# Expert gate and up products as three rounded products each, with GpSimd making part of the low halves

### Which function is being tuned?

```python
def hierarchical_moe(h, w_group, b_group, w_router, b_router, w_gate, w_up, w_down):
    ...
    gates = jnp.sum(jax.nn.one_hot(expert_ids, N_EXPERTS, dtype=jnp.float32) * w_sel[..., None], axis=2)
    y = jnp.zeros_like(h)
    for e in range(N_EXPERTS):          # 16 experts, top 2 of 4 in one of 4 groups per token
        act = jax.nn.silu(h @ w_gate[e]) * (h @ w_up[e])     # 1024 -> 512, twice
        y = y + gates[..., e:e + 1] * (act @ w_down[e])      # 512 -> 1024
    return y
```

### What was edited?

- Gate and up products become three rounded products each, as the down product was: the weights are handled in half pieces (128x2048), six halves to an expert (0 and 1 gate, 2 and 3 up, 4 and 5 down). ScalarE writes the rounded high half into one of four buffers, and the low half overwrites the float32 weights in their ring slot. The slot is released when the product of its second half is done.
- The low part is made by VectorE for halves 0 to 4 and by GpSimd for half 5, ahead of the gather of a later expert in GpSimd's order.
- The gathered rows are split into a high part (ScalarE) and a low part (VectorE). The last expert's down product is split as well.
- The norm's gain now goes into the rows when they are normalised, from a row loaded by DMA.
- The places of the rows (`pos_y`, `pos_list`) are computed on VectorE behind the first two low halves of the first expert. The first two high halves are made on ScalarE before the stage begins.
- The ring becomes six tensors, and some semaphores are merged.

The diff, cut to its core:

```diff
-        with nc.sbuf_tensor("ring_r", [P, SLOTS, PW], F32R) as ring_r:
-            pass
-        ring = sb("ring", [P, SLOTS, PW])
+        with ExitStack() as views:
+            ring_r = [views.enter_context(nc.sbuf_tensor(f"ring_r{i}", [P, PW], F32R)) for i in range(SLOTS)]
+        ring = [sb(f"ring{i}", [P, PW]) for i in range(SLOTS)]
...
-        down_r = (split_r[:, 0:PW], split_r[:, C * S + WORK:C * S + WORK + PW])
+        HB = PW // 2
+        w_hi_buf = [split_r[:, a:a + HB] for a in (C * S + WORK, C * S + WORK + HB, 0, HB)]
         actT_r = split_r[:, C * S + 9216:C * S + 11264].rearrange("p (s w n) -> p s w n", s=2, w=2)
+        xgT_r = split_r[:, C * S + 2048:C * S + 6144].rearrange("p (s w n) -> p s w n", s=2, w=2)
...
+        def half_of(l, a, j):
+            p = down_piece(l, a) if j >= 4 else expert_piece(l) + (3 * a - 1 if a else 0) + j // 2
+            r = slice(j % 2 * HB, j % 2 * HB + HB)
+            return p, ring[slot(p)][:, r], ring_r[slot(p)][:, r], w_hi_buf[(2 * a + j) % 4]
+        def nth(k, a, j):
+            if a == 0:
+                return j + 1
+            if a == E:
+                return 6 * E - 5 + j
+            return 12 * k + 6 * a + j - 1
+        def low_done(l, k, a, j):
+            if j == 5:
+                return w_lo_pool(l, 2 + 2 * k + a)
+            return e_lo(l, j + 1 if a == 0 else 5 * E if a == E else 10 * k + 5 * a + j)
...
-                released[x_:x_ + 2] = [gate_done(l, 1), gate_up(l, 1)]
+                released[x_:x_ + 2] = [e_used(l, nth(0, 0, 1)), e_used(l, nth(0, 0, 3))]
                 for i in range(1, E):
-                    released[x_ + 3 * i - 1:x_ + 3 * i + 2] = [gate_done(l, i + 1), gate_up(l, i + 1), d_lo(l, 2 * i)]
-                released[x_ + 3 * E - 1] = down(l, 2 * E)
+                    released[x_ + 3 * i - 1:x_ + 3 * i + 2] = [e_used(l, nth(0, i, j)) for j in (1, 3, 5)]
+                released[x_ + 3 * E - 1] = e_used(l, 6 * E)
...
+                def weights_low(a):
+                    _, w, lo, hi = half_of(l, a, 5)
+                    pool.wait_ge(*e_hi(l, nth(0, a, 5)))
+                    done(pool, nc.gpsimd.tensor_tensor(lo, w, hi.bitcast(F32), ALU.subtract), w_lo_pool)
                 for e in range(E):
+                    if e >= 3:
+                        weights_low(e - 2)
                     if e >= 2:
                         pool.wait_ge(*xg_tp(l, 2 * (e - 1)))
                     pool.indirect_dma_start(out=xg[:, e % 2, :], out_offset=None, in_=xn_dram[:, :],
                                             in_offset=bass.IndirectOffsetOnAxis(ap=lists[:, e:e + 1], axis=0)
                                             ).then_inc(gathered[e % 2].sem, 16)
+                for a in (E - 2, E - 1, E):
+                    weights_low(a)
...
+                def weights_high(k, a, j):
+                    p, w, _, hi = half_of(l, a, j)
+                    if j % 2 == 0:
+                        wait_piece(act, p, k)
+                    if a and j >= 4:
+                        act.wait_ge(*e_used(l, nth(k, a, j - 4) if a < E else nth(0, E - 1, j - 2)))
+                    elif a == 1:
+                        act.wait_ge(*e_used(l, nth(0, 0, j + 2 if j < 2 else j - 2)))
+                    elif a:
+                        act.wait_ge(*e_used(l, nth(k, a - 1, j + 2)))
+                    nc.scalar.activation(hi, w, ACT.Copy).then_inc(e_hi.sem, 1)
+                def rows_high(k, a, half):
+                    act.wait_ge(*xg_tp(l, 2 * (2 * k + a) + half + 1))
+                    nc.scalar.activation(xgT_r[:, a % 2, 0, 512 * half:512 * half + 512], bank[6][:, :], ACT.Copy).then_inc(xg_hi.sem, 1)
+                act.wait_ge(*xn_stored(l, 1))
+                weights_high(0, 0, 0)
+                weights_high(0, 0, 1)
                 if l + 1 < DEPTH:
                     memory_keys(l + 1)
                 nc.scalar.preload_act_table_set("silu_and_others")
-                def moe_step(k, a, gu=True, dn=True):
+                def moe_step(k, a, gu=True, dn=True, nx=True):
                     i = 2 * k + a
-                    if dn and gu:
-                        p = down_piece(l, a)
-                        wait_piece(act, p, k)
-                        if a >= 2:
-                            act.wait_ge(*down(l, 2 * i - 2))
-                        for n in range(2):
-                            r = slice(n * PW // 2, (n + 1) * PW // 2)
-                            nc.scalar.activation(down_r[0][:, r], piece(p)[:, r], ACT.Copy).then_inc(d_hi.sem, 1)
+                    if gu and dn:
+                        weights_high(k, a, 4)
+                        weights_high(k, a, 5)
+                    if gu:
+                        act.wait_ge(*e_used(l, nth(k, a, 1)))
+                        nc.scalar.activation(act_[:, a % 2, :], bank[2 * (a % 2)][:, :], ACT.Silu).then_inc(silu_done.sem, 1)
                     if dn:
                         act.wait_ge(*act_tp(l, i))
-                        o = actT_r[:, (a - 1) % 2, 0, :] if gu else actT[:, (a - 1) % 2, :]
-                        nc.scalar.activation(o, bank[7][:, :], ACT.Copy).then_inc(actT_out.sem, 1)
-                    if gu:
-                        act.wait_ge(*gate_up(l, i + 1))
-                        if a >= 2:
-                            act.wait_ge(*act_ready(l, i - 1))
-                        nc.scalar.activation(sg[:, a % 2, :], bank[2 * (a % 2)][:, :], ACT.Silu).then_inc(silu_done.sem, 1)
+                        nc.scalar.activation(actT_r[:, (a - 1) % 2, 0, :], bank[7][:, :], ACT.Copy).then_inc(actT_out.sem, 1)
+                    if nx:
+                        rows_high(k, a + 1, 0)
+                        weights_high(k, a + 1, 0)
+                        weights_high(k, a + 1, 1)
+                        rows_high(k, a + 1, 1)
+                        weights_high(k, a + 1, 2)
+                        weights_high(k, a + 1, 3)
+                    elif gu:
+                        weights_high(0, E, 4)
+                        weights_high(0, E, 5)
                     if dn:
                         s = (a - 1) % 2
                         if a >= 3:
                             act.wait_ge(*y_stored[s](l, k + (a - 1) // 2))
                         for n in range(2):
-                            act.wait_ge(*down(l, 2 * i - 1 + n))
+                            act.wait_ge(*(e_used(l, nth(k, a, 5)) if n else down(l, i)))
                             nc.scalar.activation(yo[:, s, 512 * n:512 * n + 512], bank[4 + n][:, :], ACT.Copy).then_inc(y_out.sem, 1)
                         act.wait_ge(*y_out(l, 2 * i))
                         act.dma_start(y_first[i - 1], yo[:, s, :]).then_inc(y_stored[s].sem, 16)
...
-                act.wait_ge(*pos_ready(l, 1))
+                rows_high(0, 0, 0)
+                weights_high(0, 0, 2)
+                rows_high(0, 0, 1)
+                weights_high(0, 0, 3)
...
+                if name == "ffn":
+                    done(act, nc.scalar.activation(hT[:, 4:8, t * P:(t + 1) * P], bank[b][:, :].rearrange("p (c s) -> p c s", c=4),
+                                                   ACT.Copy), norm_act[name])
+                    return
...
-                done(dve, scale_(xn[:, t, :], X[:, t, :], stat(SEED + t)), norm_xn[name])
+                if name == "ffn":
+                    if t == 0:
+                        dve.wait_ge(*gain_loaded(l, 1))
+                    done(dve, nc.vector.scalar_tensor_tensor(xn[:, t, :], X[:, t, :], stat(SEED + t), rows[:, 0:D], ALU.mult, ALU.mult),
+                         norm_xn[name])
+                else:
+                    done(dve, scale_(xn[:, t, :], X[:, t, :], stat(SEED + t)), norm_xn[name])
...
+                step(nc.vector.reduce_max(stat(228), bank[1][:, T * E:T * E + E], AX.X))
+                done(dve, scale_(over[:, :], stat(228), float(P), None, ALU.is_gt), over_ready)
+                if l + 1 < DEPTH:
+                    memory_values(l + 1)
+                def weights_low(k, a, j):
+                    _, w, lo, hi = half_of(l, a, j)
+                    dve.wait_ge(*e_hi(l, nth(k, a, j)))
+                    tt(lo, w, hi.bitcast(F32), ALU.subtract).then_inc(e_lo.sem, 1)
+                def rows_low(k, a, half):
+                    dve.wait_ge(*xg_hi(l, 2 * (2 * k + a) + half + 1))
+                    r = slice(512 * half, 512 * half + 512)
+                    tt(xgT_r[:, a % 2, 1, r], bank[6][:, :], xgT_r[:, a % 2, 0, r].bitcast(F32), ALU.subtract).then_inc(xg_lo.sem, 1)
+                weights_low(0, 0, 0)
+                weights_low(0, 0, 1)
...
-                gain4 = gains[:, l, 2, :]
-                def evac_rows(half, slot):
-                    return tt(xgT[:, slot, 512 * half:512 * half + 512].rearrange("p (c s) -> p c s", c=4),
-                              bank[6][:, :].rearrange("p (c s) -> p c s", c=4),
```

(128 more changed lines are left out.)

55 lines of the change are left out of this document (26 added, 29 removed).

### What did one profiled run look like?

The page is one execution under the profiler, slowest core; times in us unless marked ns, Lnnn a source line. Parts: engine busy times, 40 slices in busy tenths (PEclk is TensorE's granted clock), DMA queues, the critical chain, the costliest instruction groups (busy, mean ns, idle before and its releaser), DMA issues.

```text
span 1595.1 us, 15722 instructions
## 1 busy us (share of the span) xinstructions
PE 1408.6 (88%) x5700; PEld 962.2 (60%) x5700; DVE 690.8 (43%) x1273; ACT 522.3 (33%) x923; POOL 117.8 (7%) x134
## 2 busy tenths in 40 slices
PE   4999889788989999999669999879795999999990
PEld 3788655676745555555358875558672555555550
DVE  4535368533533333333263534872343333333325
ACT  3332355324313232222344223641340223333322
POOL 1000012100000000000130001120000000000002
PEclk9999978799899999999979996879896999999995
DMA  8431000031379999997562200000424899999914
GB/s 294 165 120 50 4 1 1 27 138 74 117 264 352 357 356 355 356 355 290 201 206 106 80 27 1 1 1 1 159 109 183 318 361 362 360 353 359 350 74 184
DMA packets 52845, 297.90 MB, mean 187 GB/s; under 512 B 8848, under 2 KB 11952, under 8 KB 39216
## 3 DMA queue, kind: packets, MB, share of 16 engines
q1 hardware_dynamic: 32192, 243.28, 40.2%
q0 software_dynamic: 8944, 32.93, 6.0%
q10 hardware_dynamic: 11648, 20.91, 3.4%
HBM read 272.98 MB, written 24.12 MB: 186 GB/s over the span
## 4 chain that ended last, share of the span: by engine, by line
PE 80%; DVE 10%; ACT 4%; issue 2%; DMA 1%; POOL 1%; ACTq 0%; POOLq 0%; DVEq 0%
PE bank L1388 70%; PE bank L1563 3%; PE bank L1722 2%; DVE st L916 2%; PE bank L1745 1%; PE bank L1401 1%; PE bank L1553 1%; DVE X L1373 1%; DVE st L913 1%; PE bank L1643 1%; POOL work L497 1%; PE bank L1587 1%; DVE hT L916 1%; DVE xn L913 1%; DVE X L916 1%
## 5 line engine op out<-in xcount | busy, mean ns | idle before, releaser
L1388 PE MATMUL bank<-ring,work 128*128 128x512 f32 (+1 forms) x1184 | 513.3, 586 | 7.1 <-DVE work L916 3.5
L1388 PEld LDWEIGHTS bank<-ring,work 128*128 128x128 f32 x1184 | 223.1, 192 | 248.5 <-issue 243.3
L1388 PE MATMUL bank<-ring_r,split_r 128*128 128x512 f32 (+1 forms) x1344 | 290.0, 377 | 3.8 <-DVE split_r L938 3.7
L1388 PEld LDWEIGHTS bank<-ring_r,split_r 128*128 128x128 f32 x1344 | 239.8, 189 | 50.5 <-issue 3.2
L916 DVE TENSOR_TENSOR split_r<-ring,split_r 128x2048 fp32r<-128x2048 f32 x60 | 134.8, 2288 | 212.5 <-ACT split_r L847 212.5
L1388 PE MATMUL bank<-split_r 128*128 128x512 f32 x720 | 172.2, 395 | 0.0
L1388 PEld LDWEIGHTS bank<-split_r 128*128 128x128 f32 x720 | 133.2, 188 | 27.6 <-issue 1.0
L916 DVE TENSOR_TENSOR work<-bank,gains 128x512 f32<-128x512 f32 x64 | 43.9, 687 | 202.9 <-PE bank L1722 202.9
L847 ACT ACTIVATE split_r<-ring 128x2048 fp32r<-128x2048 f32 x60 | 111.3, 1903 | 22.6 <-ACT work L863 17.3
L916 DVE TENSOR_TENSOR ring_r<-ring,ring_r 128x2048 fp32r<-128x2048 f32 (+1 forms) x28 | 59.9, 2140 | 124.7 <-ACT ring_r L659 124.5
L856 ACT ACTIVATE work<-bank 128x512 f32<-128x512 f32 x32 | 19.2, 599 | 264.4 <-PE bank L1388 264.4
(11 more groups left out here) (227 smaller groups left out, 1452.7 us busy)
## 6 DMA issues: line engine op xcount, KB each, us to landing
ring<-in_w_gate SPq DMA_DIRECT2D x32, 2048.0 KB, 9.4
ring<-in_w_up SPq DMA_DIRECT2D x32, 2048.0 KB, 8.6
ring<-in_w_down SPq DMA_DIRECT2D x32, 2048.0 KB, 15.1
ring<-in_w_in SPq DMA_DIRECT2D x10, 2048.0 KB, 10.6
y_dram<-work ACTq DMA_DIRECT2D x32, 512.0 KB, 9.5
ring<-in_w_out SPq DMA_DIRECT2D x4, 2048.0 KB, 8.6
xn_dram<-xn POOLq DMA_DIRECT2D x2, 2048.0 KB, 13.7
X<-in_x SPq DMA_DIRECT2D x4, 512.0 KB, 7.8
```

What stands on the lines that cost most here:

```text
L1388: return nc.tensor.matmul(o, w, v, start=first, stop=last)
```

### How long did it take before?

| | |
|---|---|
| time, median of 3 runs | 1597.5 us (1595.71 to 1600.07) |
| span of the profiled execution | 1595.1 us |
| TensorE (PE) busy | 1408.6 us, 88% |
| weight loads of TensorE (PEld) busy | 962.2 us, 60% |
| VectorE (DVE) busy | 690.8 us, 43% |
| ScalarE (ACT) busy | 522.3 us, 33% |
| GpSimd (POOL) busy | 117.8 us, 7% |
| HBM traffic over the span | 186 GB/s |
| chain that ended last | PE 80%, DVE 10%, ACT 4%, issue 2% |

### What happened to the run time?

Faster: a run takes 3.8% less time than it did.

The changed kernel takes 1532.4 us (median of 4 runs: three from 1530.4 to 1533.9, one of 1548.0) against 1597.5 us: the ratio is 0.962, with a 95% interval of 0.9575 to 0.9665. Its profiled execution spans 1529.3 us, against 1595.1 us.

The account below looks back on a forecast made before the run. TensorE was taken to bound the expert stage, with DMA and a GpSimd chain close; at 18.2 us an expert, 1597.5 - 76 + 12 = 1533.5 us, raised a little for a fuller DMA to 1537 us, range 1512 to 1566.

Parts of the forecast that it names:

- TensorE bounds the stage before and after: Expert stage: TensorE never stops, 60.00 us busy of 60 at full clock; an expert takes 20.57 us before the change.
- The step that TensorE alone would need: Expert stage: with float32 gate and up products replaced by rounded ones, TensorE alone needs about 17.2 us an expert.
- The removed float32 products: Gate and up, expert stage: sixteen float32 products at 0.878 us each, 14.05 us an expert taken out.
- The added ones: Gate and up, expert stage: 48 rounded products at 0.239 us, 11.5 us, or nearer 10.5 us without pipeline tails.
- The DMA's limit: Expert stage transfers: 7.34 MB an expert at 357/0.92 = 388 GB/s takes 18.9 us, softened by six pieces ahead in the ring.
- The chain through GpSimd: Expert stage: rounding, GpSimd's low part and gather take 19.3 us; with 16.6 us of TensorE work, two steps of 18.0 us.
- The step of 18.2 us: Expert stage: time taken for one expert after the change, saving 32 x 2.4 = 76 us over both layers.
- three limits: Expert stage, per expert: TensorE alone about 17.2 us, DMA 18.9 us, the loop through GpSimd 18.0 us.
- What is given back: Both layers: later first expert, about 5 us a layer, and norm's gain, some 1 us a layer; 12 us in all.
- The later start: First expert of each layer: waits for roundings, differences and row positions on VectorE before its first product, about 5 us a layer.
- The 1 us a layer for the norm's gain: Norm's gain in each layer: some 1 us a layer of the saving given back.
- The way in which it could have ended slower: Expert stage: gathers landing in about 19 us or stacked in-order chains; 21.2 us an expert, about 1630 us; slower 0.04.

### Why was the prediction right, and which of its terms were off?

**TensorE bounds the stage before and after: right, and it is the main cause of the gain.** The prediction had TensorE busy without a break in the expert stage and counted the products taken out against those put in. Before, a step (one expert) took 20.57 us with TensorE busy throughout; after, a regular one takes 17.79 us, and its chain of waits is nothing but TensorE. The float32 products of gate and up cost 20.57 - 17.79 = 2.78 us an expert more than the 48 rounded ones. With half of the weight bytes left out the step stays at 17.8 us; with VectorE making every low part it stays there too; with GpSimd's low part alone added to the kernel before, the time is 0.9998 (0.9984 to 1.0012) of the kernel before. With the rounded products and no arithmetic on GpSimd the kernel took 1522.7 us, less than the change's 1532.4 us. So the gain comes with the rounded products and not with GpSimd's part. The smaller changes (the gain in the rows, the place of the row positions, the last expert's down product) were in every kernel with rounded products and weren't tried apart.

**The step that TensorE alone would need was put at 17.2 us and is 17.79 us.** The prediction's own terms, 20.57 - 14.05 + 10.5, give 17.0 us and not 17.2. Both prices were a little off. The removed float32 products were counted at 0.878 us, busy time with the tail of each group in it; from the start of one group to the start of what follows they take 6.86 us for eight. In the trace of the kernel before:

```profile
571.51 7.03 PE L1388 MATMUL bank<-ring,work 128*128 128x512 f32 x16
578.37 0.63 PE L1745 MATMUL bank<-ident,work 128*128 128x128 f32 x4
```

That is 0.857 us each, 13.7 us an expert instead of 14.05. The added ones were put at 10.5 us for 48, 0.219 each; 48 of them take 10.93 us, 0.228 each. Together this is the missing 0.8 us from 17.0. The Trainium skill's page "FP8 and Floating Point Precision", section "TensorE Precision Notes", says that true FP32 takes four passes through the array. The prices fit that, as a float32 product of 0.857 us takes 3.8 times the 0.228 us of a rounded one; the passes themselves can't be seen in the trace, which has two records to a float32 product.

**The DMA's limit was put at 388 GB/s, 18.9 us an expert: wrong.** The prediction divided the throughput by the busy share (357 / 0.92). In stretches of about 50 us at a share of 1.00 to 1.01 the changed kernel moves 398 to 416 GB/s, and 7.34 MB in 17.79 us is 413 GB/s. The quotient isn't a ceiling: about 357 GB/s went with a share of 0.92 in the kernel before and of 0.96 with GpSimd's part added to it, and 239 GB/s with 0.71 where half of the weight bytes were left out. The Trainium skill's page "DMA: Bandwidth & Descriptors", section "Bandwidth", measures 425 GB/s for a load of 16 MB with one core streaming; this trace's 398 to 416 GB/s, with gathers and stores between the loads, lies just under it. An estimate from that page's figure would have been 7.34 MB at 425 GB/s, 17.3 us. So the DMA isn't the limit of the changed kernel. How close it stands behind TensorE isn't shown. Where a third of the gate and up products was left out, so that TensorE needs about 14.1 us a step by estimate, the steps were 18.4 us on the mean (1539.0 us in all, without arithmetic on GpSimd), with a wait of TensorE for VectorE of 3.2 us in each. With half of the bytes left out as well, and GpSimd's arithmetic in it, they were 16.6 us.

**The chain through GpSimd was seen, and mis-sized as a limit of every step.** The prediction had a loop of 18.0 us: ScalarE rounds, GpSimd makes the low part (4.5 us), issues the gather (12.6 us to landing), and TensorE transposes the rows in the next step. (Its terms, 1.90 + 4.52 + 12.6, add up to 19.0 us and not to its 19.3, which makes the loop 17.8 us.) The median gather of the changed kernel landed in 9.1 us, and in a regular step the loop isn't felt:

```profile
DMA to landing us min/median/max: 4.2/9.1/14.7
```

Where it lands late, it is the very chain that was described. The longest step of the changed kernel (chain of waits):

```profile
535.70 4.86 POOL ring_r L580
540.56 0.26 issue
540.82 14.69 DMA work<-xn_dram,lists
555.51 0.04 issue
555.56 0.98 PE bank L1809 x4
```

and what TensorE did meanwhile (timeline of PE):

```profile
549.59 0.39 PE L1475 MATMUL bank<-ring_r,split_r 128*128 128x512 f32 x1
549.81 0.61 PE L1475 MATMUL bank<-split_r 128*128 128x512 f32 x2
550.27 0.39 PE L1475 MATMUL bank<-ring_r,split_r 128*128 128x512 f32 x1
...
552.09 0.63 PE L1862 MATMUL bank<-ident,work 128*128 128x128 f32 x4
555.56 0.98 PE L1809 MATMUL bank<-ident,work 128*128 128x128 f32 x4 [2.84 <-DMA work<-xn_dram,lists]
556.18 0.78 PE L1475 MATMUL bank<-split_r 128*128 128x512 f32 x1
556.76 0.63 PE L1475 MATMUL bank<-ring_r,split_r 128*128 128x512 f32 x1
557.18 1.05 PE L1475 MATMUL bank<-split_r 128*128 128x512 f32 x2
558.04 0.63 PE L1475 MATMUL bank<-ring_r,split_r 128*128 128x512 f32 x1
```

GpSimd does 4.86 us of arithmetic, and the gather takes 14.69 us from issue to landing. TensorE stands still for 2.84 us and then runs its next products at half speed for about 3 us (three in 1.28 us from 556.76 to 558.04, against 0.68 from 549.59 to 550.27). The granted clock is 0.55 from 555.5 to 559 us, so almost all of it at the lower level, 1.2 GHz, after 1.00 until TensorE stood still. Together the step is 4.7 us longer than a regular one. The chain cost six such steps, of 0.8, 4.7, 0.2, 1.6, 1.7 and 2.3 us, 11 us in all; the two expert stages together are 10 us longer than where VectorE makes every low part. With the gather issued ahead of the arithmetic there was none, and the kernel took 1524.0 us; with no arithmetic on GpSimd there was none either, at 1522.7 us. That GpSimd's half relieves VectorE was true and not worth anything here: a VectorE that makes all the low parts is 90% busy, and TensorE still never waits in the loop.

**The step of 18.2 us was a choice between three limits, and that the saving came out near it is partly luck.** The two stages were to save 76 us and saved 71.5. Regular steps of 17.79 us throughout would have saved 32 x 2.78 = 89 us, more than forecast. The late gathers took about 11 us of that, and the first and last experts of each layer, which have waits of their own, the rest. TensorE's step was put too short and the DMA's too long, and the late gathers took the place of a slower regular step.

**What is given back: 12 us forecast, 5.7 us found in the profiled execution, and that is partly luck too.** The later start was right for layer 0: the first gate product begins 5.57 us later, as VectorE makes two low halves and the row positions ahead of it. The 1 us a layer for the norm's gain isn't seen there: the products that count the tokens of each expert start 0.9 us earlier in layer 0 than before. In layer 1 the first gate product follows 7.10 us behind the first transposes of the gathered rows, where it was 3.96 us, but the part of the layer ahead of them was 3.2 us shorter. Most of that is code that the change leaves alone, and there the granted clock differed between executions. From the end of the first expert stage to the first gate product of the second, the profiled changed kernel took 435.1 us with a clock of 0.93 in the stretch from 115 to 215 us. The kernel in which VectorE makes every low part took 435.7 us at 0.90. The one with the gathers issued first took 439.2 us, and the one with half of the weight bytes left out 440.0 us, both at 0.83, which is also the clock of the kernel before (435.2 us). Judged by the two executions at this same clock, about 4 to 5 us are given back in layer 1 as well, some 10 us in all, near the forecast.

**The way in which it could have ended slower** needed gathers that land in 19 us or in-order chains of 21 us. The longest landing was 14.7 us, as in the kernel before, and one step in the trace did reach 22.5 us; the mechanism is real and was simply rare.

### What carries over to other kernels?

Where TensorE is busy without a break, three rounded products instead of one float32 product are worth their share (0.857 to 3 x 0.228 us here), as long as ScalarE and VectorE can split the operands within the step and the transfers still fit; count one group from its start to the start of the next, not by its busy time. A helper engine that both computes and issues transfers should issue first where another engine waits for the transfer: here the same work behind the gather instead of ahead of it gave back about 8 us. And moving work off an engine that isn't the limit buys nothing and can put a new link into a chain; ask what the receiving engine was doing in time for others.

### What did the runs show of the hardware that I had not expected?

VectorE's differences and GpSimd's work shut each other out for whole instructions, and this goes for the issue of a gather too. Timeline of the changed kernel, a regular step:

```profile
592.94 2.29 DVE L983 TENSOR_TENSOR ring_r<-ring,split_r 128x2048 fp32r<-128x2048 f32 x1 [1.39 <-ACT split_r L886]
...
594.80 4.92 POOL L580 TENSOR_TENSOR ring_r<-ring,split_r 128x2048 fp32r<-128x2048 f32 x1 [10.22 <-ACT split_r L886]
...
595.72 1.29 DVE L983 TENSOR_TENSOR split_r<-bank,split_r 128x512 fp32r<-128x512 f32 x2 [0.48 <-ACT split_r L910]
...
598.24 3.64 DVE L983 TENSOR_TENSOR ring_r<-ring,split_r 128x2048 fp32r<-128x2048 f32 x1 [1.23 <-ACT split_r L886]
...
599.99 2.71 POOL L587 DMA_INDIRECT work<-xn_dram,lists  x1 [0.27 <-POOL ring_r L580]
```

VectorE's difference starts at 598.24 us while GpSimd's runs until 599.72; it takes 3.64 us instead of 2.29, about the 1.48 us of overlap longer. The gather's issue at 599.99 takes 2.71 us instead of 0.94 and ends 0.82 us after VectorE's difference has ended (601.88). VectorE's two operations at 595.72 read PSUM beside SBUF, and aren't slowed. Where GpSimd does no arithmetic, the differences on VectorE take 2288 ns on the mean instead of 2534, but the gather's issue is still stretched, to 1.8 us. This is the exclusive lock of which the Trainium skill's page "SBUF — State Buffer", section "SBUF: two separate sides", speaks: of a VectorE operation with two SBUF inputs and a GpSimd operation that reads SBUF, the one that starts first holds the shared ports for its whole length. The traces agree, with 3.64 us for VectorE's difference and 2.71 us for the gather's issue. Here it cost no time while TensorE set the step, and it became the limit in the kernel that leaves out a third of the gate and up products and half of the weight bytes: VectorE 48.9 us busy of 50 at 16.6 us a step, against the 14.1 us that TensorE needed by estimate.

A TensorE with less to do made the kernel slower: 1539.0 us in one run against 1522.7 us, with a third of the gate and up products gone and VectorE making every low part in both. TensorE then stands still in every step, about 3.2 us, waiting for VectorE's low part of the gathered rows. The granted clock, 1.00 while TensorE never stopped, was 0.86 to 0.98 in the windows with these gaps.
